# The first two feed-forward chunks of three stages, made token-major block by block

### What is the reference?

```python
# after the retention mixer (once)
x = layer_norm(DEEPNORM_ALPHA * x + mix, ln_mix_g[layer], ln_mix_b[layer])
gate, up = jnp.split(x @ w_in, 2, axis=-1)            # w_in 1024 x 5632
f = (jax.nn.silu(gate) * up) @ w_out
...
# in each of the two hybrid layers
x = x + rms_norm(mixed, mix_post_g[l])
hn = rms_norm(x, ffn_pre_g[l])
u = depthwise_conv_centred(hn @ w_up, conv_w, conv_b)  # w_up 1024 x 5632
gate, val = jnp.split(u, 2, axis=-1)
ff = (jax.nn.gelu(gate, approximate=True) * val) @ w_down
```

### Which lines change?

In the three dense feed-forwards the first two chunks are multiplied token-major (the tokens are the stationary operand, 256 weight columns move), block 0 of both chunks ahead of block 1, into two PSUM banks of the sums; block 1 is turned between block 0's products. ScalarE copies each block's result to `acted`, and eight transposes bring the two chunks back to feature-major banks in the middle of the third chunk's tile. A product waits for the quarter of the split that it reads, here and in `turn_and_tokens`. Chunk halves are made one chunk further ahead. GpSimd no longer makes the low part of the second feed-forward chunk (VectorE does), and in the first feed-forward VectorE splits block 0 before it norms the rest of block 1.

```diff
-POOL_CHUNKS = [FFN_UP + 1, SB_IN + 1, LAYER + 1, LAYER + LAY_UP + 1]
-for _l in range(1, LAYERS):
-    POOL_CHUNKS += [LAYER + _l * LAYER_CHUNKS + 1, LAYER + _l * LAYER_CHUNKS + LAY_UP + 1]
+POOL_CHUNKS = [SB_IN + 1] + [LAYER + l * LAYER_CHUNKS + 1 for l in range(LAYERS)]
...
-            def row_transposes(t, ready, count, first=WARM):
-
-                four = open_tiles(4)
-                for b in range(TB):
-                    warm(four[3], WARM if b else first)
-                    pe.wait_ge(ready, count.next())
-                    turn_block(t, b, four[2 * b:2 * b + 2])
-                all_taken()
+            def turn_and_features(t, ready, count, first, turn_at):
...
                 four = open_tiles(4)
                 turned = n["tile"].value
+                warm(four[3], first)
                 pe.wait_ge(ready, count.next())
                 turn_block(t, 0, four[0:2])
                 warm(four[3], 3)
+                banks = [sums[(n["sum"].index + b) % 4] for b in range(TB)]
                 parts = [None, None]
+                def product(c, b, rows=range(KT), split=None):
+                    wh, wl = [w.rearrange("p (k n) -> p k n", k=KT) for w in parts[c]]
+                    o = banks[b][:, c * S:(c + 1) * S]
+                    for k in rows:
+                        if split is not None and k % 4 == 0:
+                            pe.wait_ge(flow.tile_taken, split + k // 4)
+                        xh, xl = tokens((x_high, x_low), k, b)
+                        mm(o, xh, wh[:, k, :], start=(k == 0), stop=False)
+                        nc.tensor.matmul(o, xh, wl[:, k, :], start=False, stop=False)
+                        last = nc.tensor.matmul(o, xl, wh[:, k, :], start=False, stop=(k == KT - 1))
+                    if c == 1 and k == KT - 1:
+                        last.then_inc(early_ready, 1)
+
+                pe.wait_ge(flow.sum_taken, n["sum"].value - 3)
+                parts[0] = slot()
+                product(0, 0, split=turned - 3)
+                parts[1] = slot()
+                fresh[0] = False
+                product(1, 0, range(turn_at))
+                pe.wait_ge(ready, count.next())
+                turn_block(t, 1, four[2:4])
+                product(1, 0, range(turn_at, KT))
+                pe.wait_ge(flow.sum_taken, n["sum"].value - 2)
+                product(0, 1, split=turned - 1)
+                fresh[0] = True
+                product(1, 1)
+                feature_banks = open_tiles(2)
+                n["early"].more(2)
+                done = n["early"].value
+
+                def turn_features():
+                    pe.wait_ge(early_taken, done)
+                    for c in range(2):
+                        for i in range(2):
+                            for b in range(TB):
+                                last = nc.tensor.transpose(feature_banks[c][:, i * S + b * P:i * S + (b + 1) * P],
+                                                           acted[:, b, c * S + i * P:c * S + (i + 1) * P], ident[:])
+                    last.then_inc(flow.tile_ready, 2)
+
+                return turn_features
...
-            row_transposes(x_tok, x_ready, n["x"], 0)
-            for j in range(FT):
-                feature_tile()
+            turn_features = turn_and_features(x_tok, x_ready, n["x"], 0, 3)
+            for j in range(2, FT):
+                feature_tile(turn_features if j == 2 else None)
...
-                y_transposes()
-                for j in range(FT):
-                    feature_tile()
+                turn_features = turn_and_features(y_tok, tok_ready, n["tok"], WARM, 1)
+                for j in range(2, FT):
+                    feature_tile(turn_features if j == 2 else None)
...
+            def early_features(base):
+
+                for b in range(TB):
+                    highs(base + 3 + b)
+                    act.wait_ge(early_ready, n["early"].next())
+                    nc.scalar.activation(acted[:, b, :], sums[(n["sum"].index + b) % 4][:], ACT.Copy).then_inc(early_taken, 1)
...
-            for b in range(TB):
-                norm_stats(0, b)
-                norm_scale(b)
-            for b in range(TB):
-                low_block(b)
+            norm_stats(0, 0)
+            norm_scale(0)
+            norm_sums(0, 1)
+            low_block(0)
+            norm_centre(1)
+            norm_scale(1)
+            low_block(1)
...
-                    lows(min(base + LAY_UP + s + 3, base + LAY_DOWN + 2))
+                    lows(min(base + LAY_UP + s + 4, base + LAY_DOWN + 2))
```

More of the change, by code:

```diff
@@ L347, in program @@
         tok_ready = sem("tok_ready")
+        early_ready = sem("early_ready")
+        early_taken = sem("early_taken")
         og_ready = sem("og_ready")
@@ L545, in _ @@
                     pool.dma_start(gain[:, i * D:(i + 1) * D], a[name][k // 2].partition_broadcast(P)).then_inc(gain_in, 16)
-                if k < 2:
-                    low_chunk((FFN_UP + 1, SB_IN + 1)[k])
+                if k == 1:
+                    low_chunk(SB_IN + 1)
             load_pre_gain("mix_pre_g_2", 0)
@@ L556, in _ @@
                 load_pre_gain("ffn_pre_g_2", l)
-                low_chunk(LAYER + l * LAYER_CHUNKS + LAY_UP + 1)
                 if l + 1 < LAYERS:
@@ L565, in _ @@
         def _(pe):
-            n = Counts("tile", "sum", "chunk", "x", "tok", "og", "z", "keep", "w", "rot", "mqk",
+            n = Counts("tile", "sum", "chunk", "x", "tok", "early", "og", "z", "keep", "w", "rot", "mqk",
                        "rows", "floor", "mixed", "h", "choice", at=Count(), mlstm=Count())
@@ L637, in warm @@
                     nc.tensor.matmul(bank[:, 0:P], ident[:], ident[:], start=True, stop=True)
-            def row_transposes(t, ready, count, first=WARM):
+            def turn_and_features(t, ready, count, first, turn_at):
                 four = open_tiles(4)
-                for b in range(TB):
-                    warm(four[3], WARM if b else first)
-                    pe.wait_ge(ready, count.next())
-                    turn_block(t, b, four[2 * b:2 * b + 2])
-                all_taken()
+                turned = n["tile"].value
+                warm(four[3], first)
+                pe.wait_ge(ready, count.next())
+                turn_block(t, 0, four[0:2])
+                warm(four[3], 3)
+                banks = [sums[(n["sum"].index + b) % 4] for b in range(TB)]
+                parts = [None, None]
+                def product(c, b, rows=range(KT), split=None):
[16 more added lines that the diff above has]
+                product(1, 0, range(turn_at))
+                pe.wait_ge(ready, count.next())
+                turn_block(t, 1, four[2:4])
[16 more added lines that the diff above has]
+                return turn_features
@@ L655, in turn_and_tokens, with product @@
                 warm(four[3], 3)
-                pair = open_tiles(TB)
+                i = n["tile"].index
+                n["tile"].more(TB)
+                pair = [tiles[(i + b) % 4] for b in range(TB)]
                 parts = [None, None]
-                def product(part, b, rows=range(4)):
+                def product(part, b, rows=range(4), split=None):
                     for kk in rows:
                         k = 4 * part + kk
+                        if split is not None:
+                            pe.wait_ge(flow.tile_taken, split)
                         last = mm3(pair[b][:], tokens((x_high, x_low), k, b), parts[part], slice(kk * HALF, (kk + 1) * HALF),
@@ L667, in turn_and_tokens @@
                 parts[0] = slot()
-                product(0, 0)
+                product(0, 0, split=turned - 3)
                 parts[1] = slot()
                 fresh[0] = False
-                product(1, 0, range(3))
+                product(1, 0, range(3), split=turned - 2)
                 pe.wait_ge(ready, count.next())
@@ L674, in turn_and_tokens @@
                 product(1, 0, range(3, 4))
-                pe.wait_ge(flow.tile_taken, turned)
-                product(0, 1)
+                product(0, 1, split=turned - 1)
                 fresh[0] = True
-                product(1, 1)
+                product(1, 1, split=turned)
             def mm3(o, x_parts, w_parts, cols, start, stop):
@@ L1049, in _ @@
                 assert n["chunk"].index == LAYER + l * LAYER_CHUNKS
-                def y_transposes():
-                    row_transposes(y_tok, tok_ready, n["tok"])
                 turn_and_tokens(y_tok, tok_ready, n["tok"], 4 if l else 20)
@@ L1243, in _ @@
         def _(act):
-            n = Counts("tile", "sum", "step", "var", "x", "tok", "abs", "gexp", "conv", "forget",
+            n = Counts("tile", "sum", "step", "var", "x", "tok", "early", "abs", "gexp", "conv", "forget",
                        "rows", "gtap", "prod", "chunk", land=Count(SLOTS, 16))
@@ L1355, in _ @@
             n["sum"].more(4)
-            normed_blocks(roots_first=True)
+            normed_blocks()
+            early_features(FFN_UP)
```

(14 more changed lines are left out.)

### What does the profiler show before the change?

The page is one execution under the profiler, slowest core; times in us unless marked ns, Lnnn a source line. Parts: engine busy times, 40 slices in busy tenths (PEclk is TensorE's granted clock), DMA queues, the critical chain, the costliest instruction groups (busy, mean ns, idle before and its releaser), DMA issues.

```text
span 2273.3 us, 29956 instructions
## 1 busy us (share of the span) xinstructions
PE 2228.9 (98%) x12362; PEld 1795.6 (79%) x12362; DVE 1699.0 (75%) x1743; ACT 1329.0 (58%) x1326; POOL 48.5 (2%) x48
## 2 busy tenths in 40 slices
PE   9999999999999999999999999998999999999998
PEld 9778998887677776777677767776888997888997
DVE  6565554467888889898889888887776874777883
ACT  4244444464777767776776767774455654455662
POOL 2001000000000000000000000001000001000000
PEclk9999999999999999999999999999999999999999
DMA  8444555422999999999999999995234555333552
GB/s 324 142 174 171 188 187 192 172 104 91 346 370 361 348 358 364 368 370 354 348 375 360 351 352 370 362 363 193 109 132 148 187 185 188 130 121 130 186 186 93
DMA packets 100525, 559.97 MB, mean 246 GB/s; under 512 B 9040, under 2 KB 9184, under 8 KB 55200
## 3 DMA queue, kind: packets, MB, share of 16 engines
q1 hardware_dynamic: 97008, 546.41, 65.0%
q0 software_dynamic: 3376, 11.59, 1.6%
HBM read 556.91 MB, written 1.05 MB: 245 GB/s over the span
## 4 chain that ended last, share of the span: by engine, by line
PE 89%; DVE 5%; ACT 4%; issue 1%; DMA 0%; SPq 0%; DVEq 0%; ACTq 0%
PE bank L584 41%; PE bank L684 20%; PE bank L685 20%; ACT w_high L1302 1%; DVE ring_r L1826 1%; PE bank L976 1%; PE bank L637 1%; PE bank L941 1%; PE bank L1088 1%; DVE arena_r L1814 1%; PE bank L1177 0%; PE bank L1108 0%; PE bank L631 0%; PE bank L622 0%; ACT arena L1388 0%
## 5 line engine op out<-in xcount | busy, mean ns | idle before, releaser
L1826 DVE TENSOR_TENSOR ring_r<-ring,w_high 128x2048 fp32r<-128x2048 f32 x512 | 1153.5, 2288 | 257.0 <-ACT w_high L1302 256.3
L1302 ACT ACTIVATE w_high<-ring 128x2048 fp32r<-128x2048 f32 x518 | 976.2, 1910 | 219.8 <-PE bank L584 205.3
L685 PE MATMUL bank<-w_high,arena_r 128*96 128x512 f32 (+1 forms) x2088 | 819.9, 393 | 0.0
L584 PE MATMUL bank<-w_high,arena_r 128*96 128x512 f32 (+1 forms) x1736 | 684.4, 394 | 1.0 <-DVE ring_r L1826 0.7
L684 PE MATMUL bank<-ring_r,arena_r 128*96 128x512 f32 (+1 forms) x1736 | 682.8, 393 | 0.0
L685 PEld LDWEIGHTS bank<-w_high,arena_r 128*96 128x96 f32 (+1 forms) x2088 | 356.1, 171 | 126.8
L584 PE MATMUL bank<-xT_r,w_high 128*128 128x256 f32 x1440 | 403.5, 280 | 7.7 <-DVE arena_r L1814 4.9
L584 PE MATMUL bank<-xT_r,ring_r 128*128 128x256 f32 x1440 | 404.4, 281 | 0.0
L584 PE MATMUL bank<-arena_r,w_high 128*128 128x256 f32 x1440 | 402.5, 280 | 0.0
L584 PEld LDWEIGHTS bank<-w_high,arena_r 128*96 128x96 f32 (+1 forms) x1736 | 289.9, 167 | 111.3 <-issue 2.4
L684 PEld LDWEIGHTS bank<-ring_r,arena_r 128*96 128x96 f32 (+1 forms) x1736 | 289.6, 167 | 106.7
(11 more groups left out here) (296 smaller groups left out, 1483.9 us busy)
## 6 DMA issues: line engine op xcount, KB each, us to landing
ring<-in_moe_up SPq DMA_DIRECT2D x224, 1024.0 KB, 4.8
ring<-in_moe_w_out SPq DMA_DIRECT2D x112, 1024.0 KB, 5.0
ring<-in_w_up SPq DMA_DIRECT2D x44, 1024.0 KB, 4.8
ring<-in_ffn_up SPq DMA_DIRECT2D x22, 1024.0 KB, 4.8
ring<-in_w_down SPq DMA_DIRECT2D x22, 1024.0 KB, 4.8
ring<-in_ret_vg SPq DMA_DIRECT2D x16, 1024.0 KB, 4.8
ring<-in_w_attn SPq DMA_DIRECT2D x12, 1024.0 KB, 4.9
ring<-in_ffn_w_out SPq DMA_DIRECT2D x11, 1024.0 KB, 4.8
```

The source lines that it names most:

```text
L584: ins = nc.tensor.matmul(*args, **kw)
L685: return nc.tensor.matmul(o, xl, wh, start=False, stop=stop)
L1302: nc.scalar.activation(w_high[:, i % HIGHS, :], ring[:, i % SLOTS * SLOT:(i % SLOTS + 1) * SLOT], ACT.Copy)\
L1826: tt(ring_low[:, at], ring[:, at], w_high[:, i % HIGHS, :].bitcast(F32), ALU.subtract)\
```

### How fast was the old version?

| what | value |
| --- | --- |
| time, median of 3 runs | 2279.34 us (2277.93 to 2279.75) |
| the profiled execution's own time | 2275.12 us |
| its span | 2273.3 us |
| TensorE busy | 2228.9 us (98%) |
| VectorE busy | 1699.0 us (75%) |
| ScalarE busy | 1329.0 us (58%) |
| GpSimd busy | 48.5 us |
| mean granted TensorE clock | 0.997 |
| the chain that ended last, by engine | PE 89%, DVE 5%, ACT 4%, issue 1% |

### What was predicted before the run?

TensorE was taken to set the end nearly everywhere. Gains of 2.6 (last layer), 3 (layer before), 2.5 (first feed-forward) and 1 us (input projections) summed to about 9 us, giving 2270 us, range 2266 to 2275.

### What happened to the run time?

The edit saved 0.72% of the run time.

The kernel after takes 2262.74 us (median of 4 runs, 2260.46 to 2265.57) against 2279.53 us for the kernel before: ratio 0.9928, 95% interval 0.9917 to 0.9940, or 16.8 us less. On a second chip it took 2262.53 against 2278.51 us, ratio 0.9926 (0.9909 to 0.9942). The forecast was 2270 us with 2266 to 2275, so the direction was right and the gain too small.

What follows compares the result with a forecast made beforehand.

Steps and rivals of the forecast that it cites:

- early products: At the last layer's feed-forward start, products begin on block 0 5.9 us sooner, less 1.0 us twice for transposes.
- the feed-forward part: Gains at three feed-forward starts: 2.6 us in the last layer, about 3 in the layer before, 2.5 in the first.
- small parts: Shorter split waits in three input projections, about 1 us together; subtraction moved from GpSimd to VectorE, about neutral.
- the charge for the clock: Last layer's feed-forward start: products run through a clock of 0.72 over four microseconds, estimated to cost 1.3 us.
- the finer waits: Three input projections wait for half a split less (0.65 us), giving about 1 us together.
- the base: First feed-forward: products start at about 214.5 instead of 219.0; less 2.0 us of transposes, a gain of 2.5 us.
- the move from GpSimd to VectorE: In the feed-forwards, the subtraction moved from GpSimd to VectorE was to be about neutral.
- The rival that was named: Clock stays low through block 0's 48 products, costing 5.6 us at each of three places, 2287 us; slower given 0.03.

### Why was the prediction right and wrong?

**The main cause, early products, held.** With the feed-forward part alone (GpSimd's low part and the projections' waits as before) the kernel took 2269.04 us against 2278.33, 9.3 us less; with those two small parts alone 2272.67, 5.7 us less. Together that is 15.0 of the 16.8 us. The prediction gave the feed-forward part 8.1 us and the small parts 1. It said that TensorE would begin the feed-forward products on block 0 about 5.9 us sooner and pay 2 us of transposes for it. In the trace the way from block 0's first transpose to the first product fell from 7.92 to 2.23 us in the last layer. With TensorE again waiting for both blocks, everything else of the change kept, the kernel took 2280.08 us where the kernel after took 2262.53 and that before 2278.51. So starting products on block 0 is the main cause of the gain. Without it the token-major form and the chunks made one further ahead cost time: they use up the 5.7 us of the small parts. At layer 0's feed-forward, where the clock was full in both traces, the early start is worth 4.4 us (195.6 and 191.2 us for the stage, which runs from block 0's first transpose to that of the next stage). Net of the transposes back, the feed-forward part is worth 3.5 us in each layer where the clock was full on both sides (194.7 to 191.2 and 193.3 to 189.8, against the kernel with the small parts alone).

**Wrong: the charge for the clock.** The prediction took the lower clock of the trace before (0.72 over four microseconds) as given and charged 1.3 us to the last layer, and somewhat less to the layer before, because products instead of identity matmuls would run through it. In both traces of the kernel after the clock is 1.00 at all three feed-forward starts. The layers' feed-forward stages shrank by 4.0 us each (193.8 to 189.8, and 195.2 to 191.2) and not by 2.6 and 3. Where the lower clock did come, in the kernel after with GpSimd's low part and the whole-split waits put back (0.73 in 2070 to 2075 us), the last stage took 190.8 us against 189.8: the charge was of about the right size, but the event went away. The early products alone did not take it away, since this kernel has them. What differs ahead of the turn is TensorE's idle time: 2.3 us in this kernel and in that of before, 1.6 us where GpSimd's low part is gone, because a VectorE operation ahead of the turn no longer takes 1.2 us longer. The clock fell at the turn in both layers in the two traces with 2.3 us, and at none of the 12 such places of the other six. That rests on one trace of each kernel, an association and not a test. That the event went away is not the main cause either: the 3.5 us a layer are there with the clock full on both sides, and in the kernel before with 21 instead of 12 identity matmuls the clock was full at layer 0's feed-forward, whose stage took 194.7 us against 195.2 and 191.2 after.

**Wrong: the size of the finer waits.** The prediction gave the three input projections 1 us together, half a split (0.65 us) saved where TensorE waits, which is already 1.95 us for three; it gave no reason for halving it. With this and GpSimd's low part changed alone the kernel took 2272.67 us against 2278.33, 5.7 us less (interval 3.0 to 7.7); with the low part alone 2279.64, no gain. The traces show 1.1 us at a projection's start, because the half split is saved for each of the two blocks (waits of 0.97 and 0.95 us became 0.47 and 0.35), so 3.3 us for three by direct reading. With the 0.7 us that the way to the turn shrank in each layer without GpSimd's low part, 4.7 us are read from the traces at the places themselves (in the last layer's mixer stage only 0.7 of the 1.1 us are left at its end, 158.3 to 157.6), and 4.7 us separate the runs of a mean clock of 0.996. The two small parts together were the largest mis-sized term, 5.7 us where 1 was forecast. The rest of the 5.7 us goes with a higher clock in some runs (0.998 in four of ten). The finer waits were not run alone, so their own share is not shown beyond the direct reading.

**Wrong: the base.** All terms were read from one execution of 2275.12 us while the median was 2279.34. In that execution the first feed-forward ran at full clock, 193.7 us; in the three further kernels with the old start there it took 195.2 to 195.4, with a lower clock on the first products, and 190.7 to 190.9 after. The forecast of 2.5 us for that stage fits the one trace (2.8 us); against the usual execution it is 4.5 us. The windows of the kernel before with more identity matmuls, which leaves the first feed-forward as it was, and then of the kernel after on the second chip:

```profile
215.00:220.00 5.00, 2.67 (x17) 2.43 (x18) 3.82 (x6) 3.60 (x4) 1.10 (x2) 0.89 0.60 163
220.00:225.00 5.00, 5.00 (x35) 5.00 (x35) 1.59 (x1) 0.56 (x1) 0.00 (x0) 0.77 0.78 258
```

```profile
215.00:220.00 5.00, 5.00 (x46) 5.00 (x45) 2.79 (x5) 1.57 (x3) 1.04 (x2) 1.00 0.87 288
220.00:225.00 5.00, 5.00 (x45) 5.00 (x44) 4.07 (x3) 3.60 (x3) 0.00 (x0) 1.00 0.76 152
```

In five microseconds of continuous work 35 matmuls start in the first kernel and 45 in the second.

**Right, for this part alone: the move from GpSimd to VectorE is about neutral.** Alone it gave a ratio of 1.0009 (0.9999 to 1.0018). It did remove one slow instruction per layer, a VectorE operation of 2511 ns beside GpSimd's that otherwise takes 1285, and in that trace the clock fell on the first products instead, whose stages were 0.9 and 1.0 us longer. Whether it is neutral beside the other parts was not tested.

**The rival that was named did not come.** The prediction's way to the other side was a clock that stays low through block 0's 48 products, at 5.6 us a place. In the kernel after, with only three identity-matmul calls left, the clock was full there; where the low stretch did reach these products, with GpSimd's part and the whole-split waits put back, it cost about 1 us. The whole account, from the traces of the kernel before with more identity matmuls (span 2276.6 us) and of the kernel after on the second chip (2259.6 us): feed-forwards 4.4 + 3.5 + 5.0, stick-breaking 1.1, mixers 3.0 + 1.4, and the experts' stage 1.4 longer, which is the 17.0 us between the spans. The first feed-forward starts at 210.81 us in both. Of the 3.0 us in layer 0's mixer only 1.8 are the two small parts by direct reading; the rest goes with a lower clock on that projection's products in the one trace.

### What carries over to other kernels?

When activations come in blocks and the first product waits for all of them, make the products of the first chunks with the tokens as the stationary operand, so that one block can begin alone; transposes back are cheap (1 us for two chunks here) beside products that start 5 us sooner, and what is left is 3.5 us a start. The form is worth nothing without the early start. A wait for a whole split between two halves costs its second half once for each block that passes through, so count it per block. Read the size of a gain in a 98% busy kernel from more than one execution, or at least compare the profiled execution's own time with the median first, because what idle time costs in clock differs between executions. Two small parts that each look neutral or small should be measured together as well as alone.

### What did the runs show of the hardware?

The granted clock has two levels in these traces, 1.00 and 0.50 (of 2.4 GHz, so 2.4 and 1.2): the lower windows above are mixtures of the two. In the first trace of the kernel after it was 0.50 throughout 548 to 556 us. It fell where TensorE had stood idle in part: at the starts of the stages, in the router and behind the last matmul, never between 570 and 1545 us, in the experts' long run. The Trainium skill names the same two states under "TensorE: Matmul & The Clock Gate", in "Part 1: The HAM clock gate", set "based on how busy the PE has been recently". By that rule, the traces agree: in the two layers the clock fell at block 0's turn in the two kernels where TensorE stood idle for 2.3 us just ahead of it, and in none of the other traces, where it was 1.6 us or less. Products in the place of later idle time do not prevent that fall by themselves, as one of the two kernels has them (0.92 and 0.73 in its last layer).

What had not been expected is how much the place differs between executions and what that is worth. The kernel before on the second chip had runs from 2275.88 us to 2283.28 us, those over 2280 all at a mean clock of 0.993. A low stretch costs little on identity matmuls and idle time: over the layers' turns it went with 0.5 us (stages of 195.2 and 193.8 us with one, 194.7 and 193.3 without, in the kernel with the small parts alone). On products it costs nearly its full loss: the first feed-forward took 193.7 us without and 195.2 to 195.4 us with one. So removing idle time can pay twice, once directly and once in the clock; the second part is about 2 us of the 16.0 here on the second chip, by runs of the same mean clock (2263.7 and 2263.8 against mostly 2278.0 to 2278.5 us at 0.996).

A VectorE operation with two large inputs in SBUF took 2511 ns while GpSimd's subtraction (4.91 us) ran, and 1285 ns otherwise. The Trainium skill, "SBUF — State Buffer", section "SBUF: two separate sides", states that the pair of ports which both engines share is held for a whole instruction and the other waits; by that rule, the traces agree roughly: the operation started 1.4 us before the subtraction's end and took 1.2 us longer than usual, and with the subtraction gone from GpSimd all eight such operations take 1284 to 1285 ns.
